# Strassen block sums of a decoder MLP: all on VectorE, one split instruction per engine and slab

## The chip, the cores and the metric

The kernel runs on 1 core of one Trainium2 chip. The metric is the device time of one execution in microseconds (us); smaller is better. The core's engines run side by side, each its own instructions in program order, and meet at semaphores: PE (TensorE) for matrix products, DVE (VectorE), ACT (ScalarE) and POOL (GpSimd) for elementwise work, SP (SyncE) for issuing transfers.

## The reference, cut to what matters

One inference step of a hybrid decoder layer, over 520 tokens (a prompt of 512 and 8 samples). After attention, a state-space mixer and the output projection comes the part that the change touches, the MLP with its norm:

```python
h = h + mix @ w_out
u = _rmsnorm(h, g_ffn)
h = h + jnp.square(jax.nn.relu(u @ w_up)) @ w_down     # w_up 2048 x 8192, w_down 8192 x 2048
e = _rmsnorm(p_l @ w_ple, w_ple_norm) * jax.nn.sigmoid(h @ w_ple_gate)
return h + e
```

The step also updates a recurrent state per sample, `st * exp(d*a) + x (outer) b`, which the kernel computes beside the first half of the MLP.

## The kernel before, in words

**Precision.** Every factor of a product is split in two fp32r parts: "hi" (ACT copies the fp32 tile to fp32r) and "lo" (DVE subtracts hi from the fp32 tile). PE then sums three products, hi·hi, hi·lo and lo·hi (lines 1823 to 1825).

**Strassen.** The MLP is done in 2x2 blocks with seven block products instead of eight. A *slab* is 512 rows by 256 columns of a weight matrix, that is two (q = 0, 1) 2x2 groups of 128x128 blocks A11, A12, A21, A22. From them come the weight sums S2, S3, S4 and A21 changed in place; from the activations B11, B12, B21, B22 (halves of 260 tokens) come the sums T1 to T4. A slab takes 7 x 2 x 3 = 42 matmuls of 260 columns. There are 256 slabs: 0 to 127 for w_up (*up*; 32 groups of four slabs) and 128 to 255 for w_down (*down*). The seven products collect in PSUM banks 0 to 6.

**The pipeline of a slab's weights.** SP loads it into one of three fp32 buffers `raw3` (line 651). POOL forms the sums (`w_sums`, four instructions, lines 1290 to 1294; three of them into `wsum`). ACT makes the hi part in two instructions (`w_hi`, L997 of the raw 1024 columns per partition, L999 of the 768 of sums) into `wc`. DVE makes the lo part in two (`w_lo`, L2395 and L2397). PE multiplies (`strassen`). The engines' programs are loops over a window w: in window w ACT and DVE split slab w+2, POOL sums slab w+3, while PE works on slab w. ACT's split of slab w+2 waits until PE has finished slab w-1, whose buffer it takes.

**Up.** After four slabs the seven banks hold one pair of hidden rows. ACT copies bank 4 (`p1_copy`), DVE combines the banks in seven instructions (`combine`, L2434 to L2449) and applies relu and the norm's factor (`relu`, L2454), ACT squares (L1046) and stores to DRAM (`hid_scr`). A bank is free for the next group as soon as the combine has read it. Every 13 windows POOL also does three instructions of the recurrent state (`state_step`, L1314, L1317, L1319), eight times in all.

**Down.** The hidden rows come back pair by pair (32 pairs): a load (`hidden_load`), their T sums on POOL (`t_sums`, four instructions L1306 to L1309), hi on ACT (L986, L987, L991), lo on DVE (`b_lo`, `t_lo`: L2373, L2374, L2379). `prep_window` fixes the window of that split: in the steady part pairs come at windows 139+8k and 142+8k, with their T sums one window earlier. Down slabs come in *rounds* of mostly two slabs on one of eight output groups; after each round DVE adds the seven banks to accumulators in SBUF (`gather`: L2465 three banks, L2467 and L2469 two banks each), and PE's next round waits, bank by bank, for these. A window whose slab ends a round is called an end window below (from window 133 on the odd ones).

**Start of the MLP.** The operands of the first eight pairs of u are staged one after another through the same single buffers (`stage` on ACT, T sums on POOL and two on DVE, hi, lo), each waiting for the one ahead.

## Time and profile before

| what | value |
|---|---|
| device time, median of 3 runs | 2873.52 us (2872.86 to 2875.92) |
| the profiled execution: its own time | 2880.84 us |
| the profiled execution: span, first to last instruction | 2879.1 us |
| mean granted TensorE clock, share of full speed | 0.943 |
| busy: PE / DVE / ACT / POOL | 2587.6 / 1942.9 / 1025.7 / 1852.0 us |
| MLP, first to last matmul of the slabs | 1130.6 to 2615.2 us |

Busy time is the time in which an engine has an instruction in flight. Matmuls overlap, so PE's busy share does not say how fast it goes; the number of matmuls in a stretch does. "Idle before, <- X" names what ended the wait of an engine. The granted clock has two levels, 1.2 and 2.4 GHz; 1.00 means 2.4 GHz all the time. In the timeline a row starts with start and duration in us; on DVE a next instruction can be shown starting before the end of the one ahead.

### The profile page before, as it was taken

The numbers are of one execution on the slowest core, as the hardware profiler recorded it, in microseconds if no ns is written. First come the engines' busy times: TensorE is split into PE (matmuls) and PEld (weight loads), VectorE is DVE, ScalarE is ACT, GpSimd is POOL, SyncE is SP. The second block draws the span as 40 slices with busy tenths as digits, with TensorE's granted clock in tenths as the row PEclk, the third lists the DMA queues.
The fourth block names the chain that finished last, engine by engine and source line by source line (L and its number), as shares of the span: only waits on it lengthen the run. The fifth ranks groups of instructions, "written<-read, shape, count | busy, mean of one in ns | idle before, by whom it ended". The sixth has DMA issues, their size and how long they took to land.

```text
span 2879.1 us, 49824 instructions
## 1 busy us (share of the span) xinstructions
PE 2587.6 (90%) x20223; PEld 2455.9 (85%) x20223; DVE 1942.9 (67%) x2160; ACT 1025.7 (36%) x1343; POOL 1852.0 (64%) x1466
## 2 busy tenths in 40 slices
PE   7999999966767998799999999988989898997998
PEld 7999999923346998799999999888989898987998
DVE  4277777628468225687877787887878787888433
ACT  3111111238643214443434444433434333333222
POOL 0098999200045205799999999988888888873322
PEclk9999999988877999899999999999999999998999
DMA  4388888398721333344444444543333333331223
GB/s 130 114 279 267 282 301 288 117 379 344 262 81 59 111 118 112 106 143 148 146 140 147 143 145 141 173 137 107 114 110 112 111 111 111 111 103 44 89 92 115
DMA packets 316425, 442.16 MB, mean 154 GB/s; under 512 B 16269, under 2 KB 267851, under 8 KB 315022
## 3 DMA queue, kind: packets, MB, share of 16 engines
q1 hardware_dynamic: 276600, 384.49, 40.4%
q10 hardware_dynamic: 39598, 54.50, 5.8%
q8 instruction: 159, 2.61, 0.4%
q14 instruction: 68, 0.56, 0.1%
HBM read 402.16 MB, written 36.88 MB: 152 GB/s over the span
## 4 chain that ended last, share of the span: by engine, by line
PE 41%; POOL 27%; DVE 19%; DMA 6%; issue 3%; ACT 3%; SPq 1%; POOLq 0%; ACTq 0%; DVEq 0%
PE ps L1415 7%; PE ps L1417 7%; PE ps L1420 7%; PE ps L1823 5%; PE ps L1824 5%; PE ps L1825 5%; POOL wsum L1290 5%; POOL raw L1291 5%; POOL kpage L1217 4%; POOL wsum L1294 4%; POOL wsum L1293 4%; DVE wc L2397 3%; DVE wc L2395 3%; DMA kpage<-in_cache_k 2%; DMA raw<-in_w_up 1%
## 5 line engine op out<-in xcount | busy, mean ns | idle before, releaser
L1823 PE MATMUL ps<-opl_h,wc 128*128 128x260 f32 x2296 | 667.1, 291 | 59.5 <-DVE acc L2465 47.0
L1824 PE MATMUL ps<-opl_l,wc 128*128 128x260 f32 x2296 | 663.6, 289 | 0.0
L1825 PE MATMUL ps<-opl_h,wc 128*128 128x260 f32 x2296 | 662.4, 289 | 0.0
L2395 DVE TENSOR_TENSOR wc<-raw,wc 128x1024 fp32r<-128x1024 f32 x256 | 372.9, 1457 | 252.0 <-ACT wc L997 250.4
L1415 PE MATMUL ps<-uh,wh 128*128 128x260 f32 x1952 | 515.9, 285 | 16.6 <-DVE wl L1943 14.0
L997 ACT ACTIVATE wc<-raw 128x1024 fp32r<-128x1024 f32 x256 | 271.6, 1061 | 701.6 <-PE ps L1825 509.0
L1417 PE MATMUL ps<-ul,wh 128*128 128x260 f32 x1952 | 512.6, 284 | 0.0
L1823 PEld LDWEIGHTS ps<-opl_h,wc 128*128 128x128 f32 x2296 | 448.2, 195 | 67.2 <-issue 56.8
L1943 DVE TENSOR_TENSOR wl<-raw,wh 128x1024 fp32r<-128x1024 f32 (+1 forms) x162 | 258.6, 1597 | 343.0 <-ACT wh L724 342.8
L1217 POOL TENSOR_TENSOR kpage<-kpage,qbc 128x1024 f32<-128x1024 f32 x128 | 357.1, 2824 | 157.6 <-DMA kpage<-in_cache_k 157.5
L1824 PEld LDWEIGHTS ps<-opl_l,wc 128*128 128x128 f32 x2296 | 448.6, 195 | 0.0
L1825 PEld LDWEIGHTS ps<-opl_h,wc 128*128 128x128 f32 x2296 | 447.4, 195 | 0.0
L1823 PE MATMUL ps<-ope,wc 128*128 128x260 f32 x1288 | 375.6, 292 | 65.4 <-ACT ut L1042 15.3
L724 ACT ACTIVATE wh<-raw 128x1024 fp32r<-128x1024 f32 (+1 forms) x162 | 168.2, 1040 | 671.2 <-PE ps L1420 609.3
L2397 DVE TENSOR_TENSOR wc<-wsum,wc 128x768 fp32r<-128x768 f32 x256 | 385.6, 1506 | 28.4 <-ACT wc L999 28.4
L1420 PE MATMUL ps<-uh,wl 128*128 128x260 f32 x1952 | 393.9, 283 | 0.0
L1415 PEld LDWEIGHTS ps<-uh,wh 128*128 128x128 f32 x1952 | 370.8, 190 | 18.2 <-DVE wl L1943 10.7
L1825 PE MATMUL ps<-ope,wc 128*128 128x260 f32 x1288 | 371.3, 288 | 0.0
L1824 PE MATMUL ps<-ope,wc 128*128 128x260 f32 x1288 | 371.2, 288 | 0.0
L1417 PEld LDWEIGHTS ps<-ul,wh 128*128 128x128 f32 x1952 | 370.1, 190 | 0.0
L1290 POOL TENSOR_TENSOR wsum<-raw 128x256 f32<-128x256 f32 x256 | 278.9, 1090 | 105.8 <-DVE wc L2397 98.3
L1823 PEld LDWEIGHTS ps<-ope,wc 128*128 128x128 f32 x1288 | 250.1, 194 | 71.9 <-issue 19.0
(419 smaller groups left out, 4986.4 us busy)
## 6 DMA issues: line engine op xcount, KB each, us to landing
kpage<-in_cache_k SPq DMA_DIRECT2D x128, 512.0 KB, 4.9
vpage<-in_cache_v SPq DMA_DIRECT2D x128, 512.0 KB, 6.0
raw<-in_w_up SPq DMA_DIRECT2D x128, 512.0 KB, 3.6
raw<-in_w_down SPq DMA_DIRECT2D x128, 512.0 KB, 3.4
raw<-in_w_in SPq DMA_DIRECT2D x88, 512.0 KB, 4.7
hid_scr<-hout ACTq DMA_DIRECT2D x32, 520.0 KB, 3.4
hst<-hid_scr ACTq DMA_DIRECT2D x32, 520.0 KB, 3.5
raw<-in_w_out SPq DMA_DIRECT2D x32, 512.0 KB, 3.4
```

The costliest lines, as they stand in the source:

```text
L997: A(wc[s % 3][:, 0, 0:1024], raw3[s % 3], ACT.Copy).then_inc(hi_ready, 1)
L1217: pool.tensor_tensor(kpage[:, s], kpage[:, s], qbc[:, b], ALU.mult).then_inc(s_km, 1)
L1290: pool.tensor_tensor(s3, a11, a21, ALU.subtract)
L1415: mm(ps[:, bank + 2 * m + f, 0:HALF], h_, xh[:, f * HALF:(f + 1) * HALF], start=st, stop=False)
L1417: mm(ps[:, bank + 2 * m + f, 0:HALF], h_, xl[:, f * HALF:(f + 1) * HALF], start=False, stop=False)
L1420: z = mm(ps[:, bank + 2 * m + f, 0:HALF], l_, xh[:, f * HALF:(f + 1) * HALF], start=False, stop=en)
L1823: mm(out, h_, xh, start=first and q == 0, stop=False)
L1824: mm(out, h_, xl, start=False, stop=False)
L1825: z = mm(out, l_, xh, start=False, stop=last and q == 1)
L1943: tt(wl[:, c % 2, 0:elems], raw[:, c % 2, 0:elems], wh[:, c % 2, 0:elems].bitcast(F32), ALU.subtract).then_inc(lo_ready, 1)
L2395: tt(w_[:, 1, 0:1024], raw3[s % 3], w_[:, 0, 0:1024].bitcast(F32), ALU.subtract).then_inc(lo_ready, 1)
L2397: tt(w_[:, 1, 1024:], wsum[s % 2].rearrange("p a q n -> p (a q n)"), w_[:, 0, 1024:].bitcast(F32), ALU.subtract).then_inc(lo_ready, 1)
```

## The change

Five things change together, all in the MLP.

- **Weight sums on DVE.** `w_sums` on POOL (four instructions) is gone. DVE does them in three: `w_s31` (S3 and the changed A21 in one instruction of 512 per partition) at the start of window w for slab w+3, and `w_s24` (S2, then S4, 256 each) behind the lo split of slab w+2.
- **One split instruction per engine.** Raw blocks and sums lie together in one tile `wr` (2 x 7 blocks); ACT makes hi of all 1792 columns in one instruction and DVE lo in one. ACT's split of a slab now waits for all of its sums. The load of a slab becomes two transfers of half the size.
- **T sums of the down-projection on DVE**, in three instructions instead of four, and hi and lo of a hidden pair in one instruction of 1820 each (`hidden_hi`, `hidden_lo`). POOL keeps six of the eight sums ahead of up.
- **Combine in six instructions**, the relu moved to the start of its window, and the gather cut in `gather_x` (ahead of `w_s24`) and `gather_y` (last in the window).
- Tiles move to other places; the order of products and of the waits on banks follows the new layout (one line of the table is shown).

```diff
-PRODUCTS = [(RAW_A11, 512, O_B11, 4), (SUM_S2, 128, O_T2, 5), (SUM_S3, 128, O_T3, 6), (RAW_A12, 512, O_B21, 0),
+UP_PRODUCTS = [P1, P6, P7, P2, P3, (W_A21, O_T1, 2), (W_A22, O_T4, 3)]
...
             def load_w(s):
...
-                sp.dma_start(raw3[s % 3].rearrange("p (k n) -> p k n", k=4), w_rows(s)).then_inc(w_in_[s % 3], 16)
+                rows = w_rows(s)
+                for q in range(2):
+                    half = wr[s % 3][:, q, W_A11:W_A22 + 1].rearrange("p (m c) n -> p m (c n)", m=2)
+                    sp.dma_start(half, rows[:, 2 * q:2 * q + 2]).then_inc(w_in_[s % 3], 16)
...
             def w_hi(s):
                 if s >= 2:
                     act.wait_ge(w_used, SL_MLP + 2 * (s - 2) + 2)
-                act.wait_ge(*w_sum.at(2 * s + 1))
-                A(wc[s % 3][:, 0, 0:1024], raw3[s % 3], ACT.Copy).then_inc(hi_ready, 1)
-                act.wait_ge(*w_sum.at(2 * s + 2))
-                A(wc[s % 3][:, 0, 1024:], wsum[s % 2].rearrange("p a q n -> p (a q n)"), ACT.Copy)\
-                    .then_inc(hi_ready, 1)
+                act.wait_ge(*w_sum.at(3 * s + 3))
+                A(wch[s % 3], wr[s % 3], ACT.Copy).then_inc(hi_ready, 2)
...
-                if w + 3 < ALL_SLABS:
-                    w_sums(w + 3)
...
-                for p in range(PAIR):
-                    if w == (120 if p == 0 else prep_window(p) - 1):
-                        t_sums(8 + p)
...
+            def hidden_lo(p):
+                op = ring[p % 5]
+                dve.wait_ge(*o_h.at(2 * (8 + p) + 2))
+                tt(op[1], ob[:, 1:8], op[0].bitcast(F32), ALU.subtract).then_inc(o_l.sem, 2)
...
+            def w_s31(s):
+                v = wr[s % 3]
+                dve.wait_ge(w_in_[s % 3], 32 * (s // 3 + 1))
+                tt(v[:, :, W_S3:W_A12:2], v[:, :, W_A21:W_A12].to_broadcast([P, 2, 2, P]), v[:, :, W_A11:W_S2:3],
+                   ALU.subtract).then_inc(w_sum.sem, 1)
+
+            def w_s24(s):
+                v = wr[s % 3]
+                dve.wait_ge(*w_sum.at(3 * s + 1))
+                tt(v[:, :, W_S2], v[:, :, W_A11], v[:, :, W_A21], ALU.subtract).then_inc(w_sum.sem, 1)
+                dve.wait_ge(*w_sum.at(3 * s + 2))
+                tt(v[:, :, W_S4], v[:, :, W_A12], v[:, :, W_S2], ALU.subtract).then_inc(w_sum.sem, 1)
+
             def w_lo(s):
-                w_ = wc[s % 3]
-                dve.wait_ge(hi_ready, SL_MLP + 2 * s + 1)
-                tt(w_[:, 1, 0:1024], raw3[s % 3], w_[:, 0, 0:1024].bitcast(F32), ALU.subtract).then_inc(lo_ready, 1)
                 dve.wait_ge(hi_ready, SL_MLP + 2 * s + 2)
-                tt(w_[:, 1, 1024:], wsum[s % 2].rearrange("p a q n -> p (a q n)"), w_[:, 0, 1024:].bitcast(F32),
-                   ALU.subtract).then_inc(lo_ready, 1)
+                tt(wcl[s % 3], wr[s % 3], wch[s % 3].bitcast(F32), ALU.subtract).then_inc(lo_ready, 2)
...
             for w in range(ALL_SLABS):
+                ends = w >= UP_SLABS and DOWN_AT[w - UP_SLABS][4]
+                if 4 <= w <= UP_SLABS and w % 4 == 0:
+                    relu(w // 4 - 1)
+                if w + 3 < ALL_SLABS:
+                    w_s31(w + 3)
                 if w + 2 < ALL_SLABS:
                     w_lo(w + 2)
...
+                if ends:
+                    i, n = DOWN_AT[w - UP_SLABS][0:2]
+                    gather_x(i, n)
+                if w + 3 < ALL_SLABS:
+                    w_s24(w + 3)
...
+                if w < UP_SLABS and w % 4 == 3:
+                    combine(w // 4)
...
+                for p in range(PAIR):
+                    if w == (120 if p == 0 else prep_window(p) - 1):
+                        t_sums(8 + p)
+                    if w == prep_window(p):
+                        hidden_lo(p)
+                if ends:
+                    gather_y(i, n)
```

DVE at the end of an up group, before: seven combine instructions, the two lo splits of the next window, the relu, two more splits.

```order
L2434 TENSOR_TENSOR ut_184<-ut_184,ps 128x260
L2437 TENSOR_TENSOR ut_184<-ut_184,ps 128x260
L2441 TENSOR_TENSOR hout0_182<-ut_184,ps 128x260
L2444 TENSOR_TENSOR hout0_182<-ut_184,ps 128x260
L2446 TENSOR_TENSOR ut_184<-ut_184,ps 128x260
L2447 TENSOR_TENSOR hout0_182<-ut_184,ps 128x260
L2449 TENSOR_TENSOR hout0_182<-ut_184,ps 128x260
L2395 TENSOR_TENSOR wc0_171<-raw3_0_166,wc0_171 128x1024
L2397 TENSOR_TENSOR wc0_171<-wsum0_169,wc0_171 128x768
L2454 SCALAR_TENSOR_TENSOR hout0_182<-hout0_182,rstd_57 128x1040
L2395 TENSOR_TENSOR wc1_172<-raw3_1_167,wc1_172 128x1024
L2397 TENSOR_TENSOR wc1_172<-wsum1_170,wc1_172 128x768
```

The same place after, from the last window of the group (L2385 is `w_s31`, L2397 now the one lo split, L2391 and L2393 `w_s24`).

```order
L2385 TENSOR_TENSOR wr1_167<-wr1_167 128x2x2x128
L2397 TENSOR_TENSOR wcl0_172<-wr0_166,wch0_169 128x1792
L2391 TENSOR_TENSOR wr1_167<-wr1_167 128x2x128
L2393 TENSOR_TENSOR wr1_167<-wr1_167 128x2x128
L2446 TENSOR_TENSOR hout0_182<-ut_184,ps 128x260
L2447 TENSOR_TENSOR ut_184<-ut_184,ps 128x260
L2449 TENSOR_TENSOR ut_184<-ut_184,ps 128x260
L2451 TENSOR_TENSOR ut_184<-ut_184,ps 128x260
L2453 TENSOR_TENSOR hout0_182<-ut_184,ps 128x260
L2455 TENSOR_TENSOR hout0_182<-ut_184,ps 128x520
L2461 SCALAR_TENSOR_TENSOR hout0_182<-hout0_182,rstd_68 128x1040
L2385 TENSOR_TENSOR wr2_168<-wr2_168 128x2x2x128
```

The combine now stands behind the sums of slab w+3, and the relu ahead of the next window's work on weights.

DVE in an end window of the steady down part (window 141), before: two lo splits and the gather.

```order
L2395 TENSOR_TENSOR wc2_173<-raw3_2_168,wc2_173 128x1024
L2397 TENSOR_TENSOR wc2_173<-wsum1_170,wc2_173 128x768
L2465 TENSOR_TENSOR acc45_185<-acc45_185,ps 128x780
L2467 TENSOR_TENSOR acc45_185<-acc45_185,ps 128x520
L2469 TENSOR_TENSOR acc45_185<-acc45_185,ps 128x520
```

The same window after (L2469 is `gather_x`, L2378 to L2380 the T sums in `ob`, L2477 and L2479 `gather_y`).

```order
L2385 TENSOR_TENSOR wr0_166<-wr0_166 128x2x2x128
L2397 TENSOR_TENSOR wcl2_174<-wr2_168,wch2_171 128x1792
L2469 TENSOR_TENSOR acc45_186<-acc45_186,ps 128x780
L2391 TENSOR_TENSOR wr0_166<-wr0_166 128x2x128
L2393 TENSOR_TENSOR wr0_166<-wr0_166 128x2x128
L2378 TENSOR_TENSOR ob_181<-ob_181 128x260
L2379 TENSOR_TENSOR ob_181<-ob_181 128x520
L2380 TENSOR_TENSOR ob_181<-ob_181 128x260
L2477 TENSOR_TENSOR acc45_186<-acc45_186,ps 128x520
L2479 TENSOR_TENSOR acc45_186<-acc45_186,ps 128x520
```

Sums of weights and of activations now stand between the first and the second part of the gather.

## Rows read from the trace of the kernel before

**Rows 1.** The page: busy per engine, and the load of w_down slabs (us to landing).

```profile
PE 2587.6 (90%) x20223; PEld 2455.9 (85%) x20223; DVE 1942.9 (67%) x2160; ACT 1025.7 (36%) x1343; POOL 1852.0 (64%) x1466
raw<-in_w_down SPq DMA_DIRECT2D x128, 512.0 KB, 3.4
```

**Rows 2.** Stretches: length, busy us (count) of PE, PEld, DVE, ACT, POOL; clock; DMA.

```profile
1130.60:1181.72 51.12, 28.04 (x175) 26.70 (x174) 38.49 (x37) 24.47 (x35) 34.52 (x37) 0.73 0.19 62
1181.72:1232.12 50.40, 50.40 (x422) 50.40 (x421) 37.39 (x40) 21.50 (x25) 40.63 (x36) 1.00 0.44 137
1130.60:1838.97 708.37, 660.34 (x5340) 655.01 (x5339) 549.55 (x529) 295.31 (x345) 653.21 (x551) 0.97 0.44 138
1838.97:1914.40 75.43, 60.30 (x464) 59.27 (x463) 67.96 (x70) 30.22 (x38) 67.40 (x64) 0.93 0.53 175
1914.40:2522.20 607.80, 551.08 (x4284) 544.01 (x4285) 464.62 (x438) 235.68 (x282) 526.15 (x512) 0.94 0.35 112
2522.20:2615.22 93.02, 87.63 (x684) 86.53 (x685) 78.49 (x90) 28.60 (x35) 54.99 (x57) 0.95 0.26 83
```

**Rows 3.** Waits, steady down (1950.7 to 2522.2): us in total, times, longest.

```profile
POOL wsum L1290 <- DVE wc L2397: 60.6, 24, 3.1
PE ps L1823 <- DVE acc L2465: 49.4, 17, 4.0
ACT opl_h L991 <- POOL tsum L1309: 31.4, 9, 3.5
```

**Rows 4.** Timeline, DVE and POOL, down: POOL is idle ahead of 2055.50, for 3.10 us.

```profile
2053.27 1.23 DVE L2395 TENSOR_TENSOR wc<-raw,wc 128x1024 fp32r<-128x1024 f32 x1 [5.27 <-ACT wc L997]
2054.41 0.95 DVE L2397 TENSOR_TENSOR wc<-wsum,wc 128x768 fp32r<-128x768 f32 x1
2055.28 0.96 DVE L2465 TENSOR_TENSOR acc<-acc,ps 128x780 f32<-128x780 f32 x1
2056.16 0.69 DVE L2467 TENSOR_TENSOR acc<-acc,ps 128x520 f32<-128x520 f32 x1
...
2055.50 0.74 POOL L1290 TENSOR_TENSOR wsum<-raw 128x256 f32<-128x256 f32 x1 [3.10 <-DVE wc L2397]
```

**Rows 5.** Timeline, DVE: first three of a combine.

```profile
1329.16 0.41 DVE L2434 TENSOR_TENSOR ut<-ut,ps 128x260 f32<-128x260 f32 x1
1329.61 0.42 DVE L2437 TENSOR_TENSOR ut<-ut,ps 128x260 f32<-128x260 f32 x1
1329.95 0.42 DVE L2441 TENSOR_TENSOR hout<-ut,ps 128x260 f32<-128x260 f32 x1
```

**Rows 6.** Timeline, ACT and DVE, down: a hi split and the lo split behind it.

```profile
2062.26 1.06 ACT L997 ACTIVATE wc<-raw 128x1024 fp32r<-128x1024 f32 x1 [3.23 <-PE ps L1825]
2063.22 0.83 ACT L999 ACTIVATE wc<-wsum 128x768 fp32r<-128x768 f32 x1
...
2063.35 1.64 DVE L2395 TENSOR_TENSOR wc<-raw,wc 128x1024 fp32r<-128x1024 f32 x1 [2.27 <-ACT wc L997]
```

**Rows 7.** Timeline, DVE and POOL, a state step; then its line (ns min/median/max).

```profile
1363.36 2.65 DVE L2397 TENSOR_TENSOR wc<-wsum,wc 128x768 fp32r<-128x768 f32 x1
...
1362.30 2.89 POOL L1314 TENSOR_TENSOR stm<-stm,ecol 128x1024 f32<-128x1024 f32 x1
...
L1314 POOL TENSOR_TENSOR stm<-stm,ecol x8: 1902/2882/2890, 1220.2 to 1713.0; 128x1024 f32<-128x1024 f32 x8
```

**Rows 8.** Stretches around a PE stall in down, and one in up; columns as in rows 2.

```profile
2040.40:2044.40 4.00, 0.01 (x1) 0.04 (x1) 2.51 (x4) 1.90 (x2) 3.84 (x5) 0.84 0.44 133
2044.40:2051.98 7.58, 7.58 (x43) 7.58 (x44) 3.59 (x4) 0.84 (x1) 7.26 (x9) 0.64 0.41 139
1365.00:1376.00 11.00, 9.62 (x80) 9.41 (x80) 8.48 (x11) 3.69 (x5) 10.53 (x11) 1.00 0.32 96
```

**Rows 9.** Timeline, start of the MLP: ACT waits for POOL's T and weight sums.

```profile
1131.39 1.07 ACT L991 ACTIVATE opl_h<-tsum 128x1040 fp32r<-128x1040 f32 x1 [4.60 <-POOL tsum L1309]
1166.47 1.06 ACT L997 ACTIVATE wc<-raw 128x1024 fp32r<-128x1024 f32 x1 [4.00 <-POOL raw L1291]
```

More of the change, by code:

```diff
@@ L965, in square @@
                 act.wait_ge(h_a, c + 1)
-                A(sqo, hT[:, 2 * c:2 * c + 2, :], ACT.Square).then_inc(h_q, 1)
+                if c < 7:
+                    A(sqo, hT[:, 2 * c:2 * c + 2, :], ACT.Square).then_inc(h_q, 1)
+                else:
+                    A(sqo[:, 0], hT[:, 14], ACT.Square)
+                    A(sqo[:, 1], h15, ACT.Square).then_inc(h_q, 1)
             def store_h(g):
-                act.dma_start(h_scr[g], hT[:, 2 * g:2 * g + 2, :]).then_inc(hs_out, 16)
+                for m in range(2):
+                    act.dma_start(h_scr[g, :, m], h_of(g)[m]).then_inc(hs_out, 16)
             def stage(k):
@@ L1808, in norm_sum, with strassen @@
                 last.then_inc(h_s, 1)
-            def strassen(s, ops, first, last, bank_free):
+            def strassen(s, products, ops, first, last, bank_free):
                 pe.wait_ge(lo_ready, SL_MLP + 2 * s + 4)
-                w_ = wc[s % 3]
-                for x, (off, qstep, o, bank) in enumerate(PRODUCTS):
+                for x, (wb, o, bank) in enumerate(products):
                     if first:
@@ L1876, in _ @@
                 pe.wait_ge(*o_l.at(2 * (8 + pairs[1] + 1)))
-                strassen(s, [ring[p % 5] for p in pairs], first, last_, down_bank_free(i))
+                strassen(s, DOWN_PRODUCTS, [ring[p % 5] for p in pairs], first, last_, down_bank_free(i))
                 if s in (246, 249, 252):
@@ L2400, in out_done @@
             def out_done(g):
                 dve.wait_ge(w_used, SL_OUT + 4 * (g + 1) + 2)
-                dve.tensor_copy(hT[:, 2 * g:2 * g + 2].rearrange("p m (h n) -> p m h n", h=2),
-                                group_view(G_OUT + g)).then_inc(h_e, 1)
+                if g < 7:
+                    dve.tensor_copy(hT[:, 2 * g:2 * g + 2].rearrange("p m (h n) -> p m h n", h=2),
+                                    group_view(G_OUT + g)).then_inc(h_e, 1)
+                else:
+                    for m in range(2):
+                        ins = dve.tensor_copy(halves(h_of(g)[m]), bank_view(G_OUT + g, m))
+                    ins.then_inc(h_e, 1)
@@ L2414, in _ @@
             lo(SL_OUT + 30)
+            w_s31(0)
             b_lo(1, up_op[1])
+            w_s24(0)
             t_lo(1, up_op[1])
             lo(SL_OUT + 31)
+            w_s31(1)
+            w_s24(1)
             w_lo(0)
@@ L2424, in _ @@
             out_done(7)
+            w_s31(2)
+            w_s24(2)
             t_sums(4)
@@ L2499, in _ @@
                     link(dve.reciprocal(rstd, rstd))
-                if 4 <= w <= UP_SLABS and w % 4 == 0:
-                    relu(w // 4 - 1)
-                if w < UP_SLABS:
-                    if w % 4 == 3:
-                        combine(w // 4)
-                elif DOWN_AT[w - UP_SLABS][4]:
-                    i, n = DOWN_AT[w - UP_SLABS][0:2]
-                    if w == ALL_SLABS - 1:
-                        lo(SL_PLE, elems=512)
-                    gather(i, n)
+                if w < UP_SLABS and w % 4 == 3:
+                    combine(w // 4)
+                if w == ALL_SLABS - 1:
+                    lo(SL_PLE, elems=512)
+                for p in range(PAIR):
[5 more added lines that the diff above has]
+                    gather_y(i, n)
                     if n < 4 and i == LAST_ROUND[n]:
                         finish_h(n)
-                for p in range(PAIR):
-                    if w == prep_window(p):
-                        b_lo(8 + p, ring[p % 5])
-                        t_lo(8 + p, ring[p % 5])
                 if w in (247, 250, 253):
```

203 lines of the change are left out of this document (93 added, 110 removed).

## The prediction

> **What bounds the kernel now.** I read the page first, then stretches of the MLP, then waits and timelines inside them. The page has PE, DVE and POOL all busy for long [rows 1], so shares decide nothing. The stretches do: matmuls per time. In the quiet part of up ten slabs take 50.40 us at full clock [rows 2], 5.04 us per slab; PE is the bound there and nothing on DVE or POOL can make it faster. At that rate 256 slabs take 1290 us; the MLP takes 1484.6, from 1130.60 to 2615.22 [rows 2]. The 194 us between are all that this change can touch:
> - start of the MLP (slabs 0 to 3): 51.12 us for 20.16, 31 lost;
> - rest of up (slabs 4 to 126): 708.37 - 51.12 = 657.25 for 123 x 5.04 = 619.9, 37 lost. Undisturbed slabs run at PE's pace, so I give it to the eight state steps, 4.7 each;
> - the change to down (slabs 127 to 137): 75.43 for 55.44, 20 lost;
> - steady down (slabs 138 to 239): 607.8 for 514.1, 94 lost, that is 47.67 per eight slabs instead of 40.32;
> - the last 16 slabs: 93.02 for 80.64, 12 lost.
>
> In steady down the waits form a ring: POOL waits for DVE's lo split, ACT for POOL's T sums, PE for DVE's gather, up to 4.0 us at a time [rows 3]. Both engines stretch each other: a POOL sum of 256 takes 0.74 us alone [rows 4], and a DVE split of 768 takes 0.95 us with POOL idle [rows 4] but 2.65 us beside a state step [rows 7]. The 4.0 us stall also costs clock: the slab behind it took 7.58 us at a granted 0.64 [rows 8]. In up a stretch with 1.4 us of idle PE (11.00 less 9.62) stayed at 1.00 [rows 8].
>
> **The price of DVE's new instructions.** With POOL out of the way 768 take 0.95 and 1024 take 1.23 us [rows 4]: 1.1 ns per element and 0.13 to 0.15 fixed. So the single split of 1792 takes 2.03, 1820 take 2.06. Sums of 512 I price by the 520 at 0.69, those of 256 by the 260 at 0.41 [rows 4, 5]. That their strided, repeated inputs cost as much as plain ones is an estimate; half more would be the upper end. The next instruction starts 0.08 to 0.09 before the end of the one ahead when it does not need it [rows 4], 0.04 behind when it does (1329.16 + 0.41 to 1329.61) [rows 5].
>
> [...]
>
> **The new loop.** ACT's one split takes 1.06 + 0.83 less one fixed part of about 0.14 [rows 6], 1.75 us, and DVE starts 0.03 behind it [rows 6]. It waits for `w_s24` of the same slab, which DVE does only behind the lo split of the slab ahead. So there is now a ring DVE, ACT, DVE: last sum, 0.03, hi 1.75, 0.03, lo (1.95 to the next start), S2 0.41, 0.04, S4 0.41: 4.6 us. That is under PE's 5.04. `w_s31` fits into ACT's 1.75.
>
> **Up.** In the fourth window the ring is opened: behind S4 come the combine (0.33 + 0.45 + 0.33 + 0.45 + 0.33 + 0.73 = 2.6 us), the relu (1.15 by its 1040 at this rate), `w_s31`, the lo split and the sums, together 7.1 from S4 to S4. Four windows: 7.1 + 3 x 4.6 = 20.9 us for PE's 20.16. The banks tie PE to the combine, so I expect +0.7 per group, +21 over 30 groups. If each ring is 0.2 shorter, this is nothing; if it is 0.2 longer, +39.
>
> **State steps.** They stay on POOL, three in a row now. One holds DVE's two-input work for 1.88 us (2.65 against 0.95 puts 1.70 on the split [rows 7], its own shortest time is 1.90 [rows 7]). Two blocks in full and one half covered by ACT's split: 4.4 each, 35 in all against 37: -2. With no cover 5.7 each (+8), with all covered -37.
>
> **Start.** ACT's waits for POOL, 4.60 and 4.00 us [rows 9], are in the chain of operands; POOL's weight sums stood ahead of the T sums. They go, DVE gets 1.5 us of sums per slab, and half clock ends earlier (0.73 there [rows 2]). I take -10, between 0 and -16.
>
> **Change to down.** I laid out windows 125 to 137 by the same prices. The last combine and `hidden_lo` of pair 1 stand in one window, so slab 128 starts 6.5 us late; windows 128 to 133 hold a gather each or a hidden pair and lose 1 to 1.5 each. Sum 73 for 75.4: -2. The new wait on DVE, T sums on the load of the hidden rows, falls into it (about 1 us; behind it stand the gather or the combine, for which PE waits).
>
> **Steady down.** DVE's starts per window: sums and split 0.60 + 1.94 + 0.45 + 0.33 = 3.3; in the four end windows of eight the gather, 0.88 + 2 x 0.61 = 2.1; T sums 1.5 and `hidden_lo` 1.97 twice each. Sum 8 x 3.3 + 4 x 2.1 + 7 = 41.8 us per eight slabs, already above PE's 40.32: DVE becomes the bound here. Laid out in order from window 138, with S the start of PE's slab:
> - 139 (gather, `hidden_lo`): `gather_x` ends 0.15 behind PE, `gather_y` comes 1.2 late for the fourth product: 1.35 lost.
> - 140: only weights; S4 ends 0.9 behind S141, so 141 waits for ACT until S141 + 2.7.
> - 141 (gather, T sums): `gather_x` ends 0.7 behind PE, `gather_y` another 0.7: 1.4 lost.
> - 142 `hidden_lo`, 143 gather: `gather_x` 1.35 late: 1.35 lost.
> - 144, 145: DVE waits for ACT once more (1.25), nothing lost.
>
> Period 40.32 + 4.1 = 44.4, and DVE enters the next one 1.7 us behind as it entered this. None of these stalls is as long as 4.0, so I keep the clock at 1.00. 102 slabs are 12.75 periods: 566 for 607.8, -42. Ends: 41.8 if no wait is left (-75), 47.7 if each is half as long again (0).
>
> **Last 16 slabs**: the accumulators are finished on DVE beside the gathers, +1. SP issues two loads instead of one; they have 5.5 us from the split that frees the buffer to `w_s31` and land in 3.4 [rows 1]. Nothing. Ahead of and behind the MLP nothing changes.
>
> **Sum**: -10 + 21 - 2 - 2 - 42 + 1 = -34. The profiled execution took 2880.84, 7.3 over the median of 2873.52, so I take it off the median: 2839 us, its own range 2815 to 2865.
>
> **Rivals.**
> - *DVE and ACT keep ahead.* Waits overlap better than laid out: no loss per up group (-21), state steps half covered (-18), down near DVE's own sum (42.6 per period, -23). 2839 - 62 = 2777. For it: up already runs with DVE busy 37.4 of 50.4 us [rows 2]. Against: the ring is one behind the other by the program. Chance 0.20.
> - *The ring becomes the bound in up (slower).* At 5.1 us per ring instead of 4.6, each group costs 1.5 more (+46) and down three rings per period (+19): 2904. From 4.85 on the change loses. For it: dearer strided sums and waits on several semaphores fall all into the ring. Against: every link of it has a row. Chance 0.18.
> - *The clock falls with the short stalls.* One slab per period at 7.58 instead of 5.04 [rows 8] takes back 2.5 x 12.75 = 32: 2871, no difference. Against: it held over 1.4 us in up [rows 8]. Chance 0.08.
> - *No overlap between DVE's instructions.* 0.085 more for some 40 starts per period (3.4 x 12.75 = 43) and 10 per up group (+26): 2908. [...] Rows 4 speak against it. Chance 0.03.
>
> **How the numbers follow.** The forecast has 0.51. Two runs differ by about 0.2%, 5.7 us, in what can be told. Faster: the forecast but for 0.01 at its edge, and the first rival, 0.70. Same: that edge and the clock, 0.09. Slower: ring and no overlap, 0.21. The range runs from 2775, with most of the first rival in it, to 2893, with the clock's case and the lower part of the ring's.
>
> **What would show it.** Right: POOL with nothing between the last state step and the end of down; DVE the busiest elementwise engine there, near 41.8 of each 44.4 us; the split of 1792 at 2.03 and ACT's at 1.75; PE's idle time in down released by the gather, none over 2 us, granted clock near 1.00 from 1914 on; up groups at 20.9. Wrong: sums of 512 over 0.8 us, a ring over 4.85 us, the steady period at 47 or more, or at 42 with PE idle on the weights' lo split.

## The result, and the profile after

The changed kernel takes 2888.58 us (median of 5 runs, 2886.39 to 2894.99), the kernel before in the same measurement 2875.92 (5 runs, 2872.86 to 2880.68): ratio 1.0045, 95% interval 1.0027 to 1.0063. It is slower by about 13 us, 0.45%; 34 us faster was forecast (2839). The profiled execution of after took 2886.39 us, with a span of 2884.6.

Of the page of after, first busy time and share of each engine, then two groups (busy us, mean ns of one | idle time before them and what ended it):

```profile
PE 2576.0 (89%) x20223; PEld 2433.1 (84%) x20223; DVE 2082.7 (72%) x2663; ACT 981.2 (34%) x1033; POOL 608.7 (21%) x308
...
L1013 ACT ACTIVATE wch<-wr 128x1792 fp32r<-128x1792 f32 x256 | 436.1, 1704 | 928.8 <-DVE wr L2393 818.0
L2397 DVE TENSOR_TENSOR wcl<-wr,wch 128x1792 fp32r<-128x1792 f32 x256 | 524.7, 2050 | 167.9 <-ACT wch L1013 165.0
```

GpSimd lost two thirds of its work [rows 1] and DVE gained only 140 us. But the last two lines point at each other: ACT's hi split waits for DVE's last sum (L2393), DVE's lo split waits for ACT's hi split. ACT is busy a third of the time and yet stands in DVE's way.

The same five stretches as in [rows 2], cut at the same slabs; columns as there:

```profile
1126.73:1175.44 48.71, 28.80 (x175) 27.47 (x173) 40.97 (x44) 25.36 (x36) 12.43 (x9) 0.75 0.20 66
1175.44:1868.17 692.73, 643.52 (x5168) 637.16 (x5167) 565.65 (x707) 248.97 (x185) 59.53 (x24) 0.97 0.42 136
1868.17:1946.42 78.25, 60.04 (x464) 58.10 (x463) 71.73 (x94) 26.53 (x17) 0.00 (x0) 0.93 0.54 171
1946.42:2524.95 578.53, 532.13 (x4285) 517.58 (x4285) 537.64 (x668) 215.85 (x128) 0.00 (x0) 1.00 0.37 118
2524.95:2623.47 98.52, 86.87 (x684) 85.35 (x685) 84.80 (x118) 27.66 (x20) 0.53 (x1) 0.97 0.23 76
```

| stretch (us) | before | after | change | forecast |
|---|---|---|---|---|
| ahead of the MLP | 1130.6 | 1126.7 | -3.9 | 0 |
| start, slabs 0 to 3 | 51.1 | 48.7 | -2.4 | -10 |
| rest of up, slabs 4 to 126 | 657.3 | 692.7 | +35.5 | +19 |
| change to down, 127 to 137 | 75.4 | 78.3 | +2.8 | -2 |
| steady down, 138 to 239 | 607.8 | 578.5 | -29.3 | -42 |
| last 16 slabs | 93.0 | 98.5 | +5.5 | +1 |
| behind the MLP | 263.9 | 261.2 | -2.7 | 0 |

The signs in the two large stretches are as forecast: up loses, steady down gains. Up lost nearly twice what was set for it, down gained 29 where 42 was set, and the three small stretches missed 17 together. The clock in steady down rose from 0.94 to 1.00. In the rest of up PE waits above all for the combine (who for whom: us in total, times, longest):

```profile
PE ps L1809 <- DVE ut L2447: 35.6, 21, 4.7
```

DVE and ACT in a quiet piece of up (start us, duration, line, in brackets the idle time before and who ended it):

```profile
1255.16 0.43 DVE L2393 TENSOR_TENSOR wr<-wr 128x256 f32<-128x256 f32 x1
1255.50 0.69 DVE L2385 TENSOR_TENSOR wr<-wr 128x512 f32<-128x512 f32 x1
1257.51 2.03 DVE L2397 TENSOR_TENSOR wcl<-wr,wch 128x1792 fp32r<-128x1792 f32 x1 [1.31 <-ACT wch L1013]
1259.45 0.42 DVE L2391 TENSOR_TENSOR wr<-wr 128x256 f32<-128x256 f32 x1
1259.90 0.42 DVE L2393 TENSOR_TENSOR wr<-wr 128x256 f32<-128x256 f32 x1
...
1255.70 1.70 ACT L1013 ACTIVATE wch<-wr 128x1792 fp32r<-128x1792 f32 x1 [2.08 <-DVE wr L2393]
```

This is the ring of the prediction, turned once: last sum 0.43, 0.11 until ACT starts, hi split 1.70, 0.11 until DVE starts, lo split 1.94 to the next start, S2 0.45 to the next start. That is 4.74 us from 1255.16 to 1259.90, with DVE idle for 1.31 of it. The last sum of the fourth window starts at 1264.64, and in the next window at 1271.79:

```profile
1264.64 0.42 DVE L2393 TENSOR_TENSOR wr<-wr 128x256 f32<-128x256 f32 x1
1264.98 0.42 DVE L2446 TENSOR_TENSOR hout<-ut,ps 128x260 f32<-128x260 f32 x1
...
1269.40 2.02 DVE L2397 TENSOR_TENSOR wcl<-wr,wch 128x1792 fp32r<-128x1792 f32 x1
...
1271.79 0.42 DVE L2393 TENSOR_TENSOR wr<-wr 128x256 f32<-128x256 f32 x1
```

So four windows take 3 x 4.74 + 7.15 = 21.37 us for PE's 20.16, and the first slab of a group with no state step near it takes 6.2 us instead of 5.04.

### The profile page after: what moved, and what is told of

The parts are those of the page before. It is cut to its first block, busy times and chain, and to the rows that moved or that the text cites. A ratio compares the mean times of both kernels' runs of the same rounds, so it can differ in the third digit from the quotient of the medians.

```text
span 2884.6 us, 49034 instructions
## 1 busy us (share of the span) xinstructions
PE 2576.0 (89%) x20223; PEld 2433.1 (84%) x20223; DVE 2082.7 (72%) x2663; ACT 981.2 (34%) x1033; POOL 608.7 (21%) x308
## 4 chain that ended last, share of the span: by engine, by line
DVE 41%; PE 34%; ACT 9%; issue 5%; DMA 4%; POOL 4%; SPq 1%; ACTq 0%; DVEq 0%; POOLq 0%
DVE wcl L2397 16%; PE ps L1403 8%; PE ps L1405 8%; PE ps L1408 8%; ACT wch L1013 8%; DVE wr L2391 3%; DVE wr L2393 3%; POOL kpage L1233 3%; PE ps L1809 2%; DVE wr L2385 2%; PE ps L1810 2%; PE ps L1811 2%; DVE opl_l L2369 2%; DMA kpage<-in_cache_k 2%; DVE acc L2469 1%
## 5 line engine op out<-in xcount | busy, mean ns | idle before, releaser
L1013 ACT ACTIVATE wch<-wr 128x1792 fp32r<-128x1792 f32 x256 | 436.1, 1704 | 928.8 <-DVE wr L2393 818.0
L1809 PE MATMUL ps<-opl_h,wch 128*128 128x260 f32 x2296 | 660.9, 288 | 54.1 <-DVE acc L2469 25.5
L1810 PE MATMUL ps<-opl_l,wch 128*128 128x260 f32 x2296 | 654.4, 285 | 0.0
L1811 PE MATMUL ps<-opl_h,wcl 128*128 128x260 f32 x2296 | 653.5, 285 | 0.0
L2397 DVE TENSOR_TENSOR wcl<-wr,wch 128x1792 fp32r<-128x1792 f32 x256 | 524.7, 2050 | 167.9 <-ACT wch L1013 165.0
L1809 PEld LDWEIGHTS ps<-opl_h,wch 128*128 128x128 f32 x2296 | 439.2, 191 | 68.6 <-issue 37.9
L1809 PE MATMUL ps<-ope,wch 128*128 128x260 f32 x1288 | 376.7, 292 | 88.3 <-DVE ut L2447 35.6
L1810 PEld LDWEIGHTS ps<-opl_l,wch 128*128 128x128 f32 x2296 | 438.7, 191 | 0.0
L1811 PEld LDWEIGHTS ps<-opl_h,wcl 128*128 128x128 f32 x2296 | 438.6, 191 | 0.0
L1810 PE MATMUL ps<-ope,wch 128*128 128x260 f32 x1288 | 370.6, 288 | 0.0
L1809 PEld LDWEIGHTS ps<-ope,wch 128*128 128x128 f32 x1288 | 249.0, 193 | 99.2 <-DVE ut L2447 40.3
L1810 PEld LDWEIGHTS ps<-ope,wch 128*128 128x128 f32 x1288 | 249.7, 194 | 0.0
```

What stands on the lines that cost most here:

```text
L1013: A(wch[s % 3], wr[s % 3], ACT.Copy).then_inc(hi_ready, 2)
L1809: mm(out, h_, xh, start=first and q == 0, stop=False)
L1810: mm(out, h_, xl, start=False, stop=False)
L1811: z = mm(out, l_, xh, start=False, stop=last and q == 1)
L2397: tt(wcl[s % 3], wr[s % 3], wch[s % 3].bitcast(F32), ALU.subtract).then_inc(lo_ready, 2)
```

## The experiments

The theory after these rows is **ring**: the two large misses come from one chain, DVE's sums, ACT's one hi split, DVE's lo split, in which each waits for the one ahead. The first rival is **amount**: DVE simply has too much to do in the windows with a combine or a gather, in whatever order. The second is **steps**: what up lost belongs to the state steps on GpSimd.

In the table, rest of up (slabs 4 to 126) and the time of eight slabs in steady down (mean of slabs 152 to 231) are from the starts of PE's slabs in each profile; the time is the median. The kernel before took 2874.9 to 2877.4 beside the experiments.

| kernel | rest of up | eight slabs, down | time |
|---|---|---|---|
| before | 657.3 | 47.69 | 2875.9 |
| after | 692.7 | 45.24 | 2888.6 |
| sums first | 650.9 | 44.38 | 2827.2 |
| after, no state steps | 655.9 | 45.24 | 2849.5 |
| before, no state steps | 620.5 | 47.66 | 2842.2 |
| sums first, no state steps | 622.8 | 44.38 | 2803.7 |
| hi split in two parts | 656.0 | 44.20 | 2835.4 |
| hi split in seven parts | 741.0 | 47.82 | 2977.3 |
| T sums of down on GpSimd | 697.1 | 45.96 | 2906.6 |
| weight sums on GpSimd | 670.5 | 43.86 | 2836.4 |
| sums first, gather first | 651.8 | 43.04 | 2812.6 |
| the same, steps paced | 632.8 | 43.04 | 2794.1 |
| the same, steps aligned | 620.0 | 43.04 | 2777.4 |
| the same, down's weight sums on GpSimd | 619.8 | 46.05 | 2822.7 |

**Sums first.** The same work in another order:

```
                 if w + 3 < ALL_SLABS:
                     w_s31(w + 3)
+                    w_s24(w + 3)
                 if w + 2 < ALL_SLABS:
                     w_lo(w + 2)
...
-                if w + 3 < ALL_SLABS:
-                    w_s24(w + 3)
```

> The changed kernel with one reordering: DVE does both sums S2 and S4 of slab w+3 ahead of the lo split of slab w+2, not behind it. Work and engines are the same. Theory 'ring': in the trace of the changed kernel last sum, ACT's split, DVE's lo split and the next two sums follow one another in 4.74 us (1255.16 to 1259.90), and four windows take 3 x 4.74 + 7.15 = 21.4 us for PE's 20.16. With the sums first ACT splits while DVE does the lo split of the slab ahead, so the ring is open: the 1.2 us per group go (30 x 1.2 = 36), steady down falls from 45.2 us per eight slabs to DVE's own 41.8 to 42.6 (12.75 periods: 33 to 44), and state steps find a lead and may cost less (0 to 20). From 2888.6: 2800, between 2785 and 2825. Rival 'amount': DVE has too much to do in the fourth window and in the end windows, the order does not matter: 2880 to 2890, first slab of a group still near 6.2.

Measured 2827.22 (2818.05 to 2830.92), ratio to the kernel before 0.9822 (0.9797 to 0.9846). Groups away from a state step start with a slab of about 5.05 again. DVE is busy for 576 us in the rest of up, more than in after, and PE is through it 42 us earlier; "amount" has fallen for up. The time is 2 us above the range given, because steady down stopped at 44.38 and did not reach DVE's own 41.8 to 42.6. Its waits:

```profile
ACT wch L1013 <- PE ps L1811: 349.9, 101, 7.4
...
PE ps L1809 <- DVE acc L2469: 32.2, 31, 2.3
DVE wcl L2397 <- ACT wch L1013: 16.9, 13, 2.6
```

ACT now waits for PE to free a buffer, so the splits are ahead. What PE still waits for is the gather (L2469), up to 2.3 us.

**The state steps left out**, of after, of before and of "sums first": each leaves out the three GpSimd instructions of a step, and with them the new state. The edit in all three, with the broadcast operands cut to "...":

```
-                    step(pool.tensor_tensor(stm, stm, ecol[:, t, 0:NB]..., ALU.mult))
-                elif k == 1:
-                    step(pool.tensor_tensor(bbm, bbm, xdt[:, t]..., ALU.mult))
-                else:
-                    pool.tensor_tensor(stm, stm, bbm, ALU.add).then_inc(u_n, 1)
+                elif k == 2:
+                    pool.sem_inc(u_n, 1)
```

> The changed kernel without the three GpSimd instructions of each of the eight state steps (their loads, stores and waits stay; the new state is left out of the output). Theory 'ring': rest of up lost 73 us, 30 groups x 1.2 = 36 of it by the ring and the other 37 by the eight steps (4.6 each): 2888.6 - 37 = 2852, between 2845 and 2862, and groups still start with a slab of about 6.2 us. Rival 'steps': DVE is set back by the steps and never recovers, so all 73 go with them: 2816, groups at 20.2.

> The kernel before without the same three GpSimd instructions (the new state is left out). The prediction's step: the loss of 37 us in the rest of up belongs to the eight steps, 4.7 each, so 2876 - 37 = 2839 (2832 to 2846) and slabs 4 to 126 at 5.04 to 5.08 each. Rival: part of these 37 us is GpSimd's weight sums beside DVE, which stay: 2850 to 2870.

> The first kernel (sums first) without the GpSimd instructions of the state steps (the new state is left out). Theory 'ring' with a lead: once DVE can work ahead it has 20.16 - 18.7 = 1.5 us to spare in each group and slab buffers for one slab of lead, so a set-back of some 6 us by a step is half absorbed; without the steps 10 to 25 us less than with them, and rest of up within 5 us of 123 x 5.04 = 620. Rival 'no lead': the steps cost 4.6 each as before, 37 less.

Measured 2849.47 (2848.09 to 2850.57, ratio 0.9900, 0.9877 to 0.9923), 2842.19 (2839.28 to 2845.80, ratio 0.9875, 0.9851 to 0.9900) and 2803.65 (2799.69 to 2805.40, ratio 0.9738, 0.9715 to 0.9761). The rest of up without the steps, columns as in [rows 2]; of after:

```profile
1177.10:1833.03 655.93, 626.75 (x5168) 620.68 (x5167) 528.93 (x707) 248.98 (x185) 0.00 (x0) 1.00 0.45 144
```

of before:

```profile
1181.78:1802.29 620.51, 620.51 (x5169) 620.51 (x5168) 455.77 (x492) 261.09 (x310) 518.89 (x490) 1.00 0.49 152
```

of "sums first":

```profile
1177.42:1800.24 622.82, 620.08 (x5169) 619.24 (x5167) 541.41 (x709) 249.23 (x185) 0.00 (x0) 1.00 0.47 152
```

The second row settles the prediction's split of before: without the steps all 123 slabs run at PE's pace, so the steps cost 657.3 - 620.5 = 36.8 there, 4.6 each. In after they cost 692.7 - 655.9 = 36.8 too. So "steps" has fallen: what up lost by the change is what the first row still has over 620, 36 us in 30 groups, 1.2 each; there nearly all groups take 21.2 to 21.7 us, as worked out above. With the sums first they cost 28 in that stretch (650.9 - 622.8): the lead took up only 9 of the 37. What a step does to DVE in after:

```profile
1281.27 2.01 DVE L2393 TENSOR_TENSOR wr<-wr 128x256 f32<-128x256 f32 x1
1283.20 2.38 DVE L2385 TENSOR_TENSOR wr<-wr 128x512 f32<-128x512 f32 x1
1285.51 4.17 DVE L2397 TENSOR_TENSOR wcl<-wr,wch 128x1792 fp32r<-128x1792 f32 x1
...
1281.05 1.94 POOL L1311 TENSOR_TENSOR stm<-stm,ecol 128x1024 f32<-128x1024 f32 x1 [69.78 <-DMA bbm<-bc_scr]
1283.07 1.97 POOL L1314 TENSOR_TENSOR bbm<-bbm,xdt 128x1024 f32<-128x1024 f32 x1
1285.11 2.69 POOL L1316 TENSOR_TENSOR stm<-stm,bbm 128x1024 f32<-128x1024 f32 x1
```

Three DVE instructions of 0.43, 0.69 and 2.03 us take 8.56 beside three steps in a row, 5.4 us more.

**The ring shortened and lengthened at ACT**, with DVE's order as in after. Two parts:

```
-                act.wait_ge(*w_sum.at(3 * s + 3))
-                A(wch[s % 3], wr[s % 3], ACT.Copy).then_inc(hi_ready, 2)
+                act.wait_ge(*w_sum.at(3 * s + 1))
+                A(wch[s % 3][:, :, 0:W_S2], wr[s % 3][:, :, 0:W_S2], ACT.Copy).then_inc(hi_ready, 1)
+                act.wait_ge(*w_sum.at(3 * s + 3))
+                A(wch[s % 3][:, :, W_S2:], wr[s % 3][:, :, W_S2:], ACT.Copy).then_inc(hi_ready, 1)
```

> The changed kernel with ACT's hi split in two instructions again: the raw blocks and S3 (1280 elements) behind the first sum, S2 and S4 (512) behind the last. DVE's order stays that of the changed kernel. Theory 'ring': between last sum and lo split now stand 0.57 us instead of 1.70, the ring is about 3.6 instead of 4.74 us, well under PE's 5.04; groups of up start with a slab of 5.04 again (30 x 1.2 = 36), steady down goes from 45.2 to about 43 per eight slabs (12.75 x 2.2 = 28), steps cost as little as with the sums first: 2888.6 - 36 - 28 - 10 = 2815, between 2800 and 2840. Rival 'sums must be ahead': what the first experiment gained came from DVE having the sums done early, not from the length of the ring; with DVE's order as it was, groups stay at 6.2 and the time at 2875 to 2890.

Seven parts, all behind the last sum:

```
                 act.wait_ge(*w_sum.at(3 * s + 3))
-                A(wch[s % 3], wr[s % 3], ACT.Copy).then_inc(hi_ready, 2)
+                for x in range(7):
+                    ins = A(wch[s % 3][:, :, x], wr[s % 3][:, :, x], ACT.Copy)
+                ins.then_inc(hi_ready, 2)
```

> The changed kernel with ACT's hi split cut in seven instructions of 256, all behind the last sum. ACT is idle two thirds of the time; DVE's and GpSimd's work stays. In the run with two parts 1280 took 1.275 and 512 took 0.621 us, 0.19 fixed of which some 0.1 overlaps: each further part adds about 0.09, six add 0.55. Theory 'ring': 4.74 becomes 5.29 us, four windows 3 x 5.29 + 7.7 = 23.6 for 20.16, so 2.2 more per group than now (66), and in steady down the two or three windows per eight slabs that wait for ACT lose 0.55 each (about 20): 2888.6 + 86 = 2975, between 2940 and 3000. Rival 'amount': ACT has room, what bounds is DVE's work: 2885 to 2900.

Two parts: 2835.42 (2826.11 to 2835.62), ratio 0.9848 (0.9833 to 0.9862). Groups away from a step start at about 5.05 again, with DVE's order untouched, so a shorter ring is enough; the sums need not come first. Two parts of the expectation missed: steady down took 44.20 where about 43 was set, and the rest of up still has 36 us over 620, so the steps cost no less than in after. Seven parts: 2977.28 (2973.86 to 2978.32), ratio 1.0347 (1.0331 to 1.0363), for 2975 expected. ACT got 145 us more to do (1126.7 against 981.2 busy), for which it has room, and the kernel took 89 more. The ring there, DVE and then ACT:

```profile
1216.32 0.42 DVE L2395 TENSOR_TENSOR wr<-wr 128x256 f32<-128x256 f32 x1
...
1219.21 2.02 DVE L2399 TENSOR_TENSOR wcl<-wr,wch 128x1792 fp32r<-128x1792 f32 x1 [1.86 <-ACT wch L1014]
...
1221.61 0.42 DVE L2395 TENSOR_TENSOR wr<-wr 128x256 f32<-128x256 f32 x1
...
1216.84 0.42 ACT L1014 ACTIVATE wch<-wr 128x256 fp32r<-128x256 f32 x1 [6.01 <-DVE wr L2395]
...
1217.17 1.94 ACT L1014 ACTIVATE wch<-wr 128x256 fp32r<-128x256 f32 x6
```

From 1216.32 to 1221.61 are 5.29 us, as worked out. The sum came out right in part by luck: the rest of up lost 48 more where 66 was set, steady down 2.58 per eight slabs (33 in 12.75 periods) where 20 was. Part of the 48 is the clock, granted at 0.94 in that stretch and at 0.97 in after; the expectation had no term for it.

**One part of the change undone.** First the T sums of down back on GpSimd (the three instructions of `t_sums` for the 32 hidden pairs in GpSimd's program instead of DVE's), then, in a kernel of its own, the weight sums (the three instructions of `w_s31` and `w_s24` in GpSimd's program instead of DVE's, one slab per window):

> The changed kernel with one part undone: the T sums of the down-projection on GpSimd again (32 pairs, three instructions each, 3.1 us of GpSimd per pair by 0.75 + 1.31 + 1.07 at 1123.9 to 1127.5, against 1.55 on DVE). Theory 'shared': 6.2 us of GpSimd per eight slabs hold DVE's two-input work up by as much or more than the 3.1 us that DVE saves: steady down at 46.5 to 49 for 45.2, 2888.6 + 25 = 2913, between 2895 and 2935. Rival 'shade': the sums fall where DVE waits for ACT or for PE, and DVE's load falls to 38.8 of 40.3: 43 to 45, 2865 to 2888.

> The changed kernel with the other part undone: the weight block sums on GpSimd (three instructions per slab, about 1.35 + 2 x 0.74 = 2.85 us), the activation sums of down still on DVE, one split instruction per engine. Theory: in up GpSimd runs the sums ahead, there is no ring through DVE, groups take 20.16 (36 less than the changed kernel), the steps cost about what they did before (4.4 each). In steady down DVE's own work is 41.8 - 8 x 1.4 = 30.6 per eight slabs, GpSimd's 23, and as in the kernel before they stretch each other: 44 to 47 per eight slabs, no better than the 45.2 now. 2888.6 - 40 = 2849, between 2830 and 2875. Rival 'GpSimd beside DVE is what cost the kernel before its 94 us in steady down': 47.7 there, 2880 to 2895.

Measured 2906.58 (2902.79 to 2908.74), ratio 1.0101 (1.0085 to 1.0117), and 2836.37 (2834.86 to 2843.96), ratio 0.9860 (0.9845 to 0.9875). So the two parts pull against each other: T sums on DVE are worth 18 us in after, weight sums on DVE, in the order written, cost 52. Steady down with the first took 45.96, less than the 46.5 to 49 set. With the second the rest of up took 670.5, 50 us over PE's pace where about 35 was set. Groups away from a step start at 5.03 to 5.05, and every slab of over 5.2 us lies within five slabs of a step, so the 50 are at the steps, 6.3 each. The steps stand in one queue with the weight sums there; that this is why they cost more was not tested.

Steady down of that run took 43.86, where 44 to 47 was set, no better than after's 45.24. So taking the weight sums off GpSimd is not what made down faster than before: as written, it slowed it. GpSimd is busy there for 460.69 of 559.02 us (columns as in [rows 2]):

```profile
1926.44:2485.46 559.02, 530.69 (x4284) 517.39 (x4285) 469.24 (x362) 218.63 (x129) 460.69 (x307) 1.00 0.38 122
```

DVE and GpSimd work side by side (busy us, mean ns of one; L2400 is the lo split, L2466 and L2474 the gather, L2394 a T sum, L1311 `w_s31`):

```profile
L2400 DVE TENSOR_TENSOR wcl<-wr,wch 128x1792 fp32r<-128x1792 f32 x102 | 225.8, 2214 | 87.9 <-ACT wch L1013 87.7
...
L2466 DVE TENSOR_TENSOR acc<-acc,ps 128x780 f32<-128x780 f32 x38 | 36.3, 955 | 0.0
...
L2394 DVE TENSOR_TENSOR ob<-ob 128x260 f32<-128x260 f32 x26 | 28.0, 1077 | 0.0
L2474 DVE TENSOR_TENSOR acc<-acc,ps 128x520 f32<-128x520 f32 x38 | 26.0, 684 | 0.0
...
L1311 POOL TENSOR_TENSOR wr<-wr 128x512 f32<-128x512 f32 x103 | 225.3, 2187 | 82.7 <-DMA wr<-in_w_down 82.7
```

**Gather first**, on top of "sums first": in the end windows the gather of the first three accumulators, too, stands ahead of the lo split.

```
                     w_s31(w + 3)
                     w_s24(w + 3)
+                if ends:
+                    i, n = DOWN_AT[w - UP_SLABS][0:2]
+                    gather_x(i, n)
                 if w + 2 < ALL_SLABS:
                     w_lo(w + 2)
...
-                if ends:
-                    i, n = DOWN_AT[w - UP_SLABS][0:2]
-                    gather_x(i, n)
```

> Sums first (2827), and in the end windows of down the gather of the first three accumulators also ahead of the lo split. In the trace of sums first one slab in eight takes 7.4 us and three 5.45 to 5.5, because PE waits for that gather, which stands behind a lo split that nobody needs yet. Theory: steady down falls from 44.2 to DVE's own 41.8 to 42.6 per eight slabs (12.75 x 2 = 25): 2802, between 2790 and 2815. Rival: the gather waits for the third product of the running slab, and the lo split behind it comes late for the next slab: 2820 to 2845.

Measured 2812.59 (2808.93 to 2815.45), ratio 0.9772 (0.9757 to 0.9787). Steady down takes 43.04 per eight slabs, a little over the 41.8 to 42.6 set; from 1903.67 on, columns as in [rows 2]:

```profile
1903.67:2456.47 552.80, 528.25 (x4284) 517.70 (x4285) 542.54 (x668) 217.53 (x129) 0.00 (x0) 1.00 0.39 123
```

DVE is busy for 98% of it: 542.5 / 12.75 = 42.6 us per eight slabs. Here "amount" fits at last, as DVE's work alone takes nearly the whole time; no run shows it by taking work from DVE with all else kept.

**The steps moved**, on top of that: released by the last weight sum of a window, one in every third window (paced), or one in every fourth, always the second of a group (aligned), with the loads and stores of the state moved along. The edit of the aligned version, loads and stores left out here:

```
-            def state_step(t, k):
+            def state_step(w, t, k):
+                pool.wait_ge(*w_sum.at(3 * (w + 3) + 3))
...
-                    if w >= 11 + k and (w - 11 - k) % 13 == 0 and (w - 11 - k) // 13 < 8:
-                        state_step((w - 11 - k) // 13, k)
+                    f = 13 + 4 * k
+                    if w >= f and (w - f) % 12 == 0 and (w - f) // 12 < 8:
+                        state_step(w, (w - f) // 12, k)
```

> As the one before, and in up the three GpSimd instructions of a state step are spread: one in every third window, released by the last weight sum of that window, instead of three in a row. With sums first the steps cost 23 us (2827.2 against 2803.7). Theory 'lead': a hold of 2 to 2.7 us at a time is taken up by DVE's lead and its spare 1.5 us per group: 15 to 20 of the 23 come back, 2785, between 2775 and 2800. Rival 'port': GpSimd takes the same time from DVE wherever it stands: as the kernel before in this list, 2800.

> Gather first and paced (2794.1), with the state steps in every fourth window instead of every third, so that all fall into the second window of a group, never beside the combine. In the trace of the paced version seven groups still start with a slab of 5.3 to 10.1 us (11 us together and one slab at half clock): those where a step met the combine or the relu. Theory 'lead': a step of 2 to 2.7 us in a window without either is covered whole: 2794 - 12 = 2782, between 2772 and 2790. Rival: the steps cost the same in any window: 2790 to 2800.

Measured 2794.09 (2783.20 to 2800.45), ratio 0.9701 (0.9678 to 0.9724), and 2777.39 (2773.51 to 2782.19), ratio 0.9663 (0.9650 to 0.9676). The rest of up with aligned steps:

```profile
1169.40:1789.44 620.04, 619.74 (x5168) 619.19 (x5167) 578.46 (x709) 249.22 (x185) 89.50 (x24) 1.00 0.47 153
```

Pacing gave back 18 us, as set (15 to 20); the time is 9 above the 2785 only because "gather first" had come out 10 above its own 2802. In the aligned version the 24 step instructions are all there, 89.5 us of GpSimd, and cost nothing: 620.04 is PE's pace. This is the fastest version, 3.4% below the kernel before.

**Down's weight sums on GpSimd**, on top of the aligned version: from slab 132 on, `w_s31` and `w_s24` in GpSimd's program.

> The aligned version (2777.4) with the weight sums of the slabs from 132 on back on GpSimd, which does nothing else there; up as it was. In the aligned version DVE is busy without a pause in steady down (98% in the same loop of the gather-first run) and sets 43.04 us per eight slabs. With the weight sums on GpSimd DVE's own work is 30.6, but in the run with all weight sums on GpSimd its lo splits were stretched and steady down took 43.9. Theory: the 43.9 held the gather behind the lo split; with the gather first 42 to 42.7 per eight slabs, 2777 - 9 = 2768, between 2760 and 2778. Rival: GpSimd beside DVE costs what it takes off: 43.0 or more, 2776 to 2790.

Measured 2822.73 (2815.08 to 2827.77), ratio 0.9806 (0.9782 to 0.9829): a clear miss, above the rival's range as well, with steady down at 46.05. Its waits there:

```profile
DVE acc L2485 <- PE ps L1827: 68.1, 26, 4.4
...
PE ps L1825 <- DVE acc L2493: 36.1, 19, 2.4
```

DVE, now with time to spare, arrives early at the gather and stands there for PE's product, up to 4.4 us, with the lo split behind it; in the "gather first" run, the same order with DVE full, this wait came once, 1.3 us. That the order is to blame fits with 43.86 for weight sums on GpSimd and the gather behind the lo split, but GpSimd's stretching of DVE is in this run as well; the two were not taken apart.

## Why the prediction was wrong

Right, by its own steps:
- PE's 5.04 us per slab, and the 37 us of the rest of up given to the state steps: 36.8 by the run without them. Also that they would cost about the same after: 35 set, 36.8 measured.
- DVE's and ACT's durations: 0.42 to 0.43 for sums of 256 (0.41 set), 0.69 for 512 (0.69), 2.03 for the lo split (2.03), 1.70 for the hi split (1.75). The unknown cost of strided inputs was nothing.
- The clock: 1.00 in steady down, so the rival of short stalls is out (2871 was its price).
- The overlap of DVE's instructions. In the quiet piece S2 starts at 1259.45, while the lo split ahead of it, of which it needs nothing, ends at 1257.51 + 2.03 = 1259.54. So the case that was priced at 2908 did not come. The Trainium skill, VectorE: DVE Perf Modes, section "The DRAIN you can't avoid", has the next instruction start when the pipeline is empty, and adds that one which is not held starts earlier; the trace agrees with the addition.

Wrong:
- **The ring, 4.74 us for 4.6.** The step that failed is the handoff, "DVE starts 0.03 behind it" [rows 6], which the prediction took for both sides of ACT. After the change it takes 0.11 on both sides. That adds 0.16; all other links came out within 0.05. A group then loses 1.2 instead of 0.7, 36 us instead of 21: 15 of the 16.5 that the rest of up missed; the steps, 36.8 for 35, are the rest. "Every link of it has a row" did not hold: no row shows ACT starting behind DVE, and the nearest case in the trace of before, the first hi split starting behind POOL's sum, took 0.09 (last section).
- **Steady down, 45.24 for 44.4**, 12.7 us in the stretch. The step that failed is "DVE waits for ACT once more (1.25), nothing lost". DVE does wait for ACT about twice per eight slabs, and it costs time. First after, then the two-part split:

```profile
DVE wcl L2397 <- ACT wch L1013: 32.9, 25, 1.3
PE ps L1809 <- DVE acc L2469: 26.2, 32, 1.3
...
DVE wcl L2399 <- ACT wch L1015: 24.4, 25, 1.4
...
PE ps L1811 <- DVE acc L2471: 16.1, 13, 1.3
```

With the two-part split both waits are shorter, and the stretch took 565.2 instead of 578.5 us, 13.3 less. Kernels with the same program for down differ by at most 1.4 there, so the ring's part is shown. That it is as large as the miss is a match of numbers; the layout was not gone through window by window.
- **The small stretches**, 7.6 at the start, 4.8 in the change to down, 4.5 in the last 16 slabs. With two parts the change took 76.5 instead of 78.3 and the last slabs 94.4 instead of 98.5, so about 6 of these 17 belong to the ring too; kernels with the same programs there differ by up to 1.4 in each. The start took 46.3 instead of 48.7, but kernels with the same start differ by 1.7. There a further piece is in the trace: the T sums on GpSimd, 0.73 + 1.61 + 2.44 us from 1160.77 to 1165.71, stood in the chain to the operands, stretched beside DVE's work (0.75 + 1.31 + 1.35 at 1123.92). The prediction counted only that the weight sums ahead of them go. What the rest is stays open.
- **The reason given for the gain in down.** The prediction gave it to GpSimd leaving DVE's way. With the weight sums back on GpSimd steady down took 43.86, with the T sums back 45.96, both far below the 47.69 of before. So neither sort of sums on GpSimd makes down as slow as before by itself. Left are both sorts together, and what is new in both of these kernels: one split instruction per engine, and the gather cut in two. These were not taken apart, so it may be luck that eight slabs came within 2% of the forecast.
- **The point of decision.** The rival "the ring becomes the bound in up" had the change lose from 4.85 us on. It lost at 4.74, because that point was worked out with all other terms at their forecast. The ring stayed under PE's 5.04, so the rival's own case (5.1) did not come: what decided is the forecast's own chain, three rings and a fourth window, a little longer than set. None of the signs named for "wrong" came either.
- Three slips in the working, none of which decided: 1.1 ns per element and 0.13 fixed make 2.10 for the split, not 2.03 (measured 2.03); two and a half blocks of 1.88 are 4.7 per state step, not 4.4 (4.6); stalls half as long again make 46.5 per eight slabs, not 47.7.

The rows add up: the misses of the table's seven stretches sum to 39.5 us; another 7.3 is the step from the profiled execution of before to its median, which was taken off, and 2.2 is how far the profiled execution of after lies under its own median. Together 49 of the 49.6 between 2839 and 2888.58.

So the change gains in down, by which of its parts is open, and gives it back in up, through a chain that no engine's busy share shows: the sums were moved to DVE behind the lo split, and the hi split of all seven blocks was put between them as one instruction.

## What to carry to other kernels

Where two engines hand one tile back and forth, add up the whole turn, handoffs included, and set it against the time of a loop: here a ring at 94% of the loop (4.74 of 5.04) left no room for the window with extra work, though ACT was idle two thirds of the time. Open it by order (produce a step earlier) or by cutting the partner's instruction so that only its tail waits. Merging two splits into one saved ACT 0.19 us each time (1.70 for 1.06 + 0.83), but it made the whole split wait for the last sum. And GpSimd's work that slows DVE cost nothing here once it was released, a piece at a time, in windows without a combine or a relu (620.04 us for the rest of up).
